# Output-projection slabs in a dead branch's buffers, query slabs earlier in the ring

**Profile.** One profiled execution on the slowest core, in us unless ns is written; L12 is line 12 of the kernel. 1 busy time (PEld: TensorE's weight loads), 2 busy tenths in 40 slices (PEclk: granted clock), 3 DMA queues, 4 the chain that ended last, 5 costly groups with the idle time before them and its releaser, 6 DMA issues.

```text
span 881.9 us, 10103 instructions; the slowest of 8 cores (872.6 to 881.9 us)
## 1 busy us (share of the span) xinstructions
PE 726.8 (82%) x3794; PEld 528.1 (60%) x3794; DVE 444.5 (50%) x950; ACT 251.9 (29%) x554; POOL 237.3 (27%) x233
## 2 busy tenths in 40 slices
PE   0459797699999999999997999879797698666665
PEld 0128686588999698975776998879342153211111
DVE  0971865641325153233746646237979854433334
ACT  1333001000722321024357422121534422332223
POOL 1260011050363122210323600004446524233300
PEclk9879898879999999989999997999999979999999
DMA  8969999402244622231252542998999999999994
GB/s 244 336 221 252 307 331 326 163 1 97 95 147 148 226 107 96 77 116 60 96 191 96 223 192 81 327 334 259 331 340 345 339 333 337 343 335 339 336 341 191
DMA packets 29473, 199.72 MB, mean 226 GB/s; under 512 B 3820, under 2 KB 4076, under 8 KB 6512
## 3 DMA queue, kind: packets, MB, share of 16 engines
q0 software_dynamic: 16816, 114.44, 39.1%
q1 hardware_dynamic: 11664, 83.56, 27.2%
q10 hardware_dynamic: 944, 1.08, 0.4%
HBM read 197.29 MB, written 1.01 MB: 225 GB/s over the span
## 4 chain that ended last, share of the span: by engine, by line
PE 49%; DMA 28%; DVE 13%; issue 4%; ACT 4%; POOL 1%; SPq 0%; DVEq 0%; POOLq 0%; ACTq 0%
PE ps L519 20%; DMA mem<-uv_in,mem 19%; PE ps L533 8%; DMA mem<-slabs_in 5%; PE ps L866 3%; DVE mem L1408 2%; DMA mem<-pos_in 2%; DVE mem L1867 2%; PE ps L782 2%; PE ps L830 2%; DMA mem<-bf_in 1%; PE ps L811 1%; PE ps L575 1%; PE ps L940 1%; PE ps L1015 1%
## 5 line engine op out<-in xcount | busy, mean ns | idle before, releaser
L1015 PE MATMUL ps<-mem 128*86 128x512 f32 x344 | 168.2, 622 | 65.2 <-ACT mem L1350 64.8
L519 PE MATMUL ps<-mem 128*128 128x256 f32 x768 | 180.7, 397 | 11.6 <-DMA mem<-slabs_in 6.6
L519 PEld LDWEIGHTS ps<-mem 128*128 128x128 f32 x768 | 152.3, 200 | 35.7 <-DMA mem<-slabs_in 7.2
L1015 PEld LDWEIGHTS ps<-mem 128*86 128x86 f32 x344 | 49.2, 158 | 180.5 <-ACT mem L1350 119.1
L1867 DVE SCALAR_TENSOR_TENSOR mem<-mem 128x1024 f32<-128x1024 f32 x86 | 105.3, 1226 | 94.2 <-DMA mem<-uv_in,mem 90.5
L2204 POOL DMA_INDIRECT mem<-uv_in,mem x86 | 99.7, 1159 | 147.4 <-DVE mem L1867 69.2
L533 PE MATMUL ps<-mem 128*128 128x128 f32 x896 | 110.4, 282 | 0.0
L533 PEld LDWEIGHTS ps<-mem 128*128 128x128 f32 x896 | 105.5, 196 | 1.7 <-issue 0.6
L1408 DVE SCALAR_TENSOR_TENSOR mem<-mem 128x1024 f32<-128x1024 f32 x48 | 59.8, 1288 | 44.3 <-DMA mem<-mods_in 44.2
L1347 ACT ACTIVATE mem<-mem 128x1 f32<-128x1 f32 x86 | 17.4, 203 | 162.5 <-DVE mem L1867 162.4
L2160 POOL TENSOR_TENSOR mem<-mem 128x192 f32<-128x192 f32 (+5 forms) x28 | 25.1, 900 | 60.8 <-PE ps L811 38.9
(11 more groups left out here) (389 smaller groups left out, 936.4 us busy)
## 6 DMA issues: line engine op xcount, KB each, us to landing
mem<-slabs_in SPq DMA_DIRECT2D x68, 1024.0 KB, 7.3
mem<-mods_in POOLq DMA_DIRECT2D x16, 1024.0 KB, 14.9
mem<-bf_in SPq DMA_DIRECT2D x4, 1024.0 KB, 17.4
mem<-x_in SPq DMA_DIRECT2D x1, 2048.0 KB, 15.9
mem<-pos_in SPq DMA_DIRECT2D x1, 2048.0 KB, 21.3
mem<-uv_in,mem POOLq DMA_INDIRECT x86, 27.2
mem<-cst_in SPq DMA_DIRECT2D x1, 1323.0 KB, 20.7
mem<-lruw_in POOLq DMA_DIRECT2D x1, 1024.0 KB, 5.2
```

What stands on the lines that cost most here:

```text
L519: mm = mm_(bank(key)[:, i * 256:(i + 1) * 256], hT[:, k, n * P:(n + 1) * P], slab(s + i)[:, k, :], start=(k == 0), stop=(k == KD - 1))
L1015: mm = mm_(ps[0:OWN, a, :], actz[:, i % NZ, :], uv_ring[i % GR][:, D + a * 512:D + (a + 1) * 512], start=(i == 0), stop=(i == OWN - 1))
```

**Old kernel.**

| | us |
|---|---|
| time, median of 3 (range) | 890.45 (889.21 to 892.48) |
| the profiled execution's own time | 883.67 |
| its span, slowest core (all cores 872.6 to 881.9) | 881.9 |
| TensorE busy | 726.8 (82%) |
| VectorE busy | 444.5 (50%) |
| ScalarE busy | 251.9 (29%) |
| GpSimd busy | 237.3 (27%) |
| a slab, median from issue to landing | 7.3 |
| a gathered piece, median from issue to landing | 27.2 |

**Computes.**

```python
    branches = jnp.stack([ya, yb, yc, yd], axis=0)
    proj = jnp.einsum('nbtw,nwd->nbtd', branches, lp['w_branch'])
    gates = jax.nn.sigmoid(p['gates'].reshape(bsz, t, N_BRANCH, D_MODEL))
    merged = jnp.einsum('btnd,nbtd->btd', gates, proj)
    out = merged @ lp['w_out']
...
    x = x + (g1 * mix).astype(x.dtype)
    h = rmsnorm(x, lp['norm2_g']) * (1.0 + sc2) + sh2
...
        q = (xb @ w_q).astype(jnp.float32).reshape(-1, PEER_HEADS, 2, PEER_DK // 2)
        s = jnp.einsum('nhpk,hpek->nhpe', q, sub_keys.astype(jnp.float32))
        s1, i1 = lax.top_k(s[:, :, 0], PEER_TOPK)
        s2, i2 = lax.top_k(s[:, :, 1], PEER_TOPK)
...
        act = jax.nn.gelu(jnp.einsum('nd,nhkd->nhk', xb, u[idx]).astype(jnp.float32)) * g
        return jnp.einsum('nhk,nhkd->nd', act, v[idx])
```

**Patch.** Three of the four `w_out` slabs (columns 0 to 767) get homes in buffers of the fourth branch that are dead by then: its weights `d_w`, its convolution output `d_xd` and its input `d_xe`. They are loaded, with the first query slab, ahead of slab 56. The fourth `w_out` slab stays in the ring. The second query slab is issued ahead of it. The ring places that the other `w_out` slabs used are filled with the query slabs 3 to 5 as the projections are done. The load of `place`, which overlaps one of the new homes, waits for the second output group.

```diff
-                  'w_out': ('out', _i), 'w_q': ('w_q', STEP_OF[_i])}.get(_n, _n)
+                  'w_out': ('out', (_i + 3) % 4), 'w_q': ('w_q', STEP_OF[_i])}.get(_n, _n)
...
+        d_w_at = kd.at
         d_w = kd.take(2048).rearrange("p (w d h j) -> p w d h j", w=2, d=2, h=4)
...
-        q_home += [wring[:, (SLABS['w_out'][0] + j) % RING, :] for j in range(RING)] + q_home[0:1]
+        q_home += [wring[:, (SLABS['w_out'][0] + 1 + j) % RING, :] for j in range(RING)] + q_home[0:1]
+        out_home = [mem[:, a:a + SLAB] for a in (d_w_at, rb0 + 4 * (XE + 4), rb0)]
...
         def query_in(i):
-            s = SLABS['w_out'][0] + i + 1
+            s = SLABS['w_out'][0] + i - 2
...
             def out(j, k0=0, k1=KD):
-                s = SLABS['w_out'][0] + j
+                w = out_home[j].rearrange("p (k c) -> p k c", k=KD) if j < 3 else slab(SLABS['w_out'][0])
                 if k0 == 0:
                     claim(('out', j))
-                    slab_wait(s)
+                    if j == 3:
+                        slab_wait(SLABS['w_out'][0])
+                    else:
+                        pe.wait_ge(*((S("ld_vec"), 64) if j < 2 else (S("ld_cst"), 32)))
                 for jj in range(2):
                     o = bank(('out', j))[:, jj * P:(jj + 1) * P]
                     for k in range(k0, k1):
-                        mm = mm_(o, slab(s)[:, k, jj * P:(jj + 1) * P], mrgT[:, k, :], start=(k == 0 and (k1 == KD or jj == 0)),
+                        mm = mm_(o, w[:, k, jj * P:(jj + 1) * P], mrgT[:, k, :], start=(k == 0 and (k1 == KD or jj == 0)),
...
             pt.memset(h2P[:, :, OWN:P], 0.0).then_inc(S("pads"), 1)
+            pool.wait_ge(*full_at(('out', 1)))
             pool.dma_start(place, place_in).then_inc(S("ld_place"), 16)
...
-            for i in range(SLABS['w_q'][0]):
+            def out_slab(j):
+                sp.dma_start(out_home[j], slabs_in[SLABS['w_out'][0] - 4 + 1 + j])\
+                    .then_inc(S("ld_vec" if j < 2 else "ld_cst"), 16)
+
+            for i in range(SLABS['w_out'][0] + 1):
...
+                if i == SLABS['proj2'][0]:
+                    sp.wait_ge(S("branches"), 2)
+                    sp.wait_ge(S("b_stored"), 1)
+                    query_slab(0)
+                    sp.wait_ge(*full_at(('ruB', 3)))
+                    out_slab(0)
+                    sp.wait_ge(S("d_w2"), 1)
+                    out_slab(1)
+                    sp.wait_ge(S("d_w2"), 2)
+                    out_slab(2)
+                if i == SLABS['w_out'][0]:
+                    sp.wait_ge(S("branches"), 3)
+                    sp.wait_ge(S("c_stored"), 1)
+                    query_slab(1)
                 if i >= RING:
                     last = LAST[i - RING]
                     sp.wait_ge(*((S("mods"), last[1]) if last[0] == 'mods' else full_at(last)))
                 src = bf_in[i - nf] if nf <= i < nf + 4 else slabs_in[i if i < nf else i - 4]
                 sp.dma_start(wring[:, i % RING, :], src).then_inc(slab_in[i % RING], 16)
-                if i == SLABS['w_out'][0] + 1:
-                    sp.wait_ge(S("branches"), 3)
-                    sp.wait_ge(S("c_stored"), 1)
-                    query_slab(0)
-                elif i == SLABS['w_out'][0] + 2:
-                    query_slab(1)
             sp.dma_start(r_sk, sk_in).then_inc(S("ld_sk"), 16)
+            sp.wait_ge(*full_at(('proj', 2, 1)))
+            query_slab(3)
+            for i in range(2):
+                sp.wait_ge(*full_at(('proj', 3, i)))
+                query_slab(4 + i)
             sp.wait_ge(S("branches"), NBR)
             sp.wait_ge(stored, 96)
+            sp.wait_ge(*full_at(('out', 0)))
             query_slab(2)
-            for j in range(RING):
-                sp.wait_ge(*full_at(('out', j)))
-                query_slab(3 + j)
+            sp.wait_ge(*full_at(('out', 3)))
+            query_slab(6)
             sp.wait_ge(*full_at(('w_q', 0)))
             query_slab(7)
```

More of the change, by code:

```diff
@@ L2299 @@
         elif name == 'w_out':
-            sl += cols(I['w_out'][0], 0, c)
+            w_out = cols(I['w_out'][0], 0, c)
+            sl += w_out[3:] + w_out[:3]
         elif name == 'w_q':
```

**Effect.** The edit saved 0.56% of the run time.

The kernel after the change takes 886.26 us (median of 5 runs) against 890.45 us; the ratio is 0.9944, 95% interval 0.9917 to 0.9971. A ratio here leaves out the runs that cores at a lower clock made longer (one of these five, at 907.26 us), and as two kernels of the experiments had hardly any others, only their stretches of the trace are read. That is a gain of 5.0 us (0.0056 of 890.45 us), between 2.6 and 7.4 us.

A forecast was written before the change was run, and what follows sets the result against it. TensorE was taken to set the pace around the output projection; 3.7 us of slab waits removed, less 0.4 us taken back, gave 3.3 us net at the end: 887.2 us, between 883.5 and 890.8.

The forecast's parts named there:

- The 3.7 us of waits for output slabs: Output projection: four TensorE waits for weight slabs, 3.7 us together, longest 2.4 us before the last slab, claimed to go.
- The 1.2 us ahead of the fourth branch's second slab: Fourth branch's projection: wait of 1.2 us claimed to stay, its slab still issued when the fourth gate frees its place.
- VectorE and ScalarE take back 0.4 us: Output projection: each group passes VectorE and ScalarE before TensorE squares it, which may take back 0.4 us.
- The loads fit into the third branch's levels: Third branch's levels: 4 MB, some 12 us of transfer, fit behind the gate slabs, with DMA engines busy for only 0.40.
- The forecast worst case: Fourth gate or third projection: the 4 MB delay its slabs, TensorE waits 5 us, time 892 us; chance of slower 0.07.
- The end moves by what the first gather gains: From 675 us to the end: same gather bytes, gathers start earlier as routing does, so the end moves by 3.3 us.
- The mis-sized term: End of the output projection: net gain of 3.3 us claimed once slab waits go and 0.4 us is taken back.

**Why the prediction held, and where it was off.**

The change was forecast to save 3.3 us (887.2 us, with 883.5 to 890.8 as the range). It saved 5.0 us by the ratio, with 2.6 to 7.4 as the interval (median 886.26 us). The forecast gave 0.34 to a gain of over 0.5% and 0.59 to less than that either way; the gain is 0.56%, and its interval, 0.29 to 0.83%, holds both.

The main cause of the outcome is that TensorE no longer waits for output slabs. Those waits were 3.0 us a core before (mean of 8 cores) and are 0.0 us on every core after, and the stretch from the first output matmul to the first query matmul fell from 23.0 to 19.1 us. The waits came from what stood in front of the slabs in the DMA queue. On the slowest core the last output slab was issued at 559.8 us and needed at 573.3 us, in time for a slab's median of 7.3 us; behind two query slabs its wait ended only at 575.6 us, 15.8 us after the issue. In the kernel before with only these two query slabs issued behind the last output slab, the stretch was 19.8 us and the waits 0.6 us; with only the first of them loaded early it was 19.9 us, the waits 0.5 us, and the time 0.9942 of the kernel before (0.9896 to 0.9988). With 1 MB more in front the longest wait grew by 3.0 us, with 0.4 MB from another engine's queue beside it by 1.1 us: at 340 GB/s they are 3.1 and 1.2 us. By the Trainium skill, "DMA: Bandwidth & Descriptors", section "Queues, rings and completion order", each DMA engine consumes the descriptors of a ring in order; the 15.8 us of the last slab agree, against a median of 7.3 us. The dead buffers do the same job in another way: with the output slabs early and both query slabs still late, the time was 0.9950 (0.9931 to 0.9970).

Step by step:

- The 3.7 us of waits for output slabs go. Right. That was the slowest core's figure; the mean core had 3.0 us. The prediction only said that earlier loads end them; it did not see that the late issue alone would have done little harm: with the query slabs behind and the issue as late as before, 0.6 us were left.
- The 1.2 us ahead of the fourth branch's second slab stay. Not borne out as a number for a core, and not settled. The mean core had 1.0 us before, and 0.5, 0.3 and 0.2 us in the three traces with early output slabs, but 0.6, 0.7, 1.0 and 1.3 us in the four kernels that left these loads, and all the output slabs, in the ring. In the trace of after some 0.4 us of the gain lie there, which is within this scatter.
- VectorE and ScalarE take back 0.4 us. Wrong. The wait for ScalarE ahead of the last squares is 0.58 us before and after.
- Left out altogether: what a wait costs beyond itself. The stretch lost 3.9 us, and only 2.8 us of the slab waits lie inside it (the rest is ahead of its first matmul). Two more terms make up the sum. The clock: on two of the eight cores of the kernel before, the block of 32 instructions behind the longest wait took 5.3 and 5.4 us instead of 3.8 us, at a granted clock of 0.67 in the one looked at; over eight cores that is 0.4 us. The stops themselves: 0.6 us for 2.5 stops a core. On the four cores with three stops and no such slow block it is 0.74 to 0.76 us, and on a core with one stop 0.20 us. Part of it is seen in two rows: in the unbroken stream after, the next block starts 0.17 us before the row of eight squares ahead of it ends (568.43 and 1.02, against 569.28 us), while before, the wait of 2.44 us for the last slab is counted from the end of that row:

```profile
572.27 1.02 PE L907 MATMUL ps<-mem 128*128 128x86 f32 x8
```

- The loads fit into the third branch's levels. Right. The DMA share in 30 us of them rose from 0.40 to 0.88, and TensorE was busy for all 30.00 us both times. The forecast worst case, waits for gate slabs, did not come.
- The end moves by what the first gather gains. It held within the scatter of the traces, some 2 us. The gathers keep the DMA engines at 0.9 or more of their time, and the stretch behind the first gather was 282.4 to 284.2 us in seven of eight traces. The trace of after had 286.8 us there, and it had lost 3.4 us before its first moved load was issued; neither came back in full, and together they are why the profiled spans are equal. With the same kernel again the stretch was 283.8 us, the slowest core 877.5 us, and the time 0.9920 (0.9882 to 0.9959).

The mis-sized term is the gain in the output projection: 3.3 us forecast, 3.9 us measured. The other 1.1 us of the trace's 5.0 us lie between the third branch's state matmuls and the first output matmul: 0.6 us are slab waits there (1.1 us before, 0.5 us after, with the wait of the first output matmul), 0.2 us a wait for VectorE on one core (1.6 us before, none after), and 0.2 us less time in the matmuls. That the last two come from the change is not shown. The size of the whole is known to about 2.4 us either way, so 3.3 us is not excluded.

**What to carry to other kernels.**

When an engine waits for a transfer, look at what was issued in front of it before looking for a buffer to load it early. Here a few moved lines, which put loads that are needed later behind loads that are needed sooner, removed 2.4 of 3.0 us of waits without a byte of memory, though what that alone does to the whole time was not settled. And price a wait of TensorE at more than its length: here 2.8 us of waits cost 3.9 us, with some 0.25 us for each stop and the matmuls behind a wait at the lower clock on two cores of eight.

In a kernel whose trace scatters by 3 us from run to run, compare stretches between two events over all cores rather than spans: the equal spans of 881.9 and 881.8 us hid a gain of 5.0 us.

**What the runs showed of the hardware.**

- Bytes in front of an awaited slab, or beside it, delayed it by about their own transfer time, whether SyncE or GpSimd issued them: +1.1 us for 0.4 MB issued by GpSimd, +3.0 us for 1 MB issued by SyncE (1.2 and 3.1 us at 340 GB/s).
- The clock fell behind waits in some cases and not in others. Behind waits of 2.1 to 2.6 us, 32 instructions took 5.3 and 5.4 us on two cores of the kernel before and 3.8 us on two others (2.1 and 2.4 us of wait; the granted clock was 0.67 on one of the former and 1.00 on one of the latter). Behind waits of 4.3 to 6.1 us, with 1 MB more in front, they took 5.4 to 6.7 us on all eight cores. Behind the constant 2.08 us ahead of the queries, 48 instructions took 5.8 us on three cores of the kernel after and 7.1 to 7.3 us on five. With the waits of the output projection gone, the dip thus still came in the queries, and part of what a core gained could go there: the stretch from the first query matmul to the first gather took 19.0 to 19.1 us instead of 18.5 us in two of the three traces with early output slabs.
